# A decoder block on one core: extra jobs behind the attention chain, sigmoids in the pairs, gates stage in place of the last transposes

## Chip, core and metric

One core of a Trainium2 chip runs the whole block. The metric is the device time of one execution in microseconds. A run is compared with the kernel before on the same chip.

## What is computed

A decoder block on 1024 tokens of width 1024, all in float32. The part that matters here:

```python
h = rmsnorm(x) * (1 + sc1) + sh1
proj = h @ w_in                       # q, k, v of 8 forgetting and 12 dilated heads, two gates of 1024
qa, ka = head_rms(...), head_rms(...) # every head's q and k
ya = forgetting_attention(qa, ka, va, log_f)          # 8 heads, causal
yd = dilated groups (three of 4 heads), merged by their softmax denominators
gate_a, gate_b = sigmoid(proj[gate_a]), sigmoid(proj[gate_b])
merged = gate_a * (ya @ w_branch_a) + gate_b * (yd @ w_branch_b)
x = x + g1 * (merged @ w_out)
# then rmsnorm and a mixture of 32 experts, two per token
```

## The kernel before

Every large product is made of three fp32r products: each operand is split into a high part (ScalarE copies it to fp32r) and a low part (VectorE subtracts the high part), and TensorE adds high x high, high x low and low x high into one PSUM bank. `_hi`, `_lo` and `_raw` name the parts; "split" below means these two operations.

Order of the work: h is built; then 15 jobs follow, five of values (`pe_values`) and ten pairs of heads (`pe_pair`, `act_pair`, `dve_pair`), pair number `jp`: 0 to 5 dilated (group g = 0, 1, 2), 6 to 9 forgetting heads ("fox", g < 0). Then come the gates stage (`pe_gates`, `act_gates`, `dve_gates`), the output projection with `w_out`, routing, and the experts. Each engine has one instruction stream written out by hand; nothing overtakes on it, and the engines meet by semaphores.

A pair begins with four projection parts (`proj(n)`, 24 matmuls each). ScalarE squares each part (`square`, L952), TensorE sums the squares per head (`sum_squares`, L839), ScalarE makes the inverse root from it (Ln L961, Exp L964 into `rs_head`), VectorE normalizes (L1064) and both split. Then 16 units u follow. In unit u TensorE turns the probabilities of u (`turn`, L870), multiplies those of u - 1 by the values (`values`, L888), and makes the scores of u + 2 (`scores`, L854). VectorE adds the bias and finds the minimum (`minimum`, L1095), ScalarE takes the exponential (`exps`, L976), the turned block is copied out of PSUM by ScalarE or VectorE in turn (`copies`, probT), and VectorE takes the result out (`result`, L1124 or L1128). In fox pairs `turn_y` (L896) turns finished rows of y at units 6, 10, 14 and behind unit 15, and ScalarE evacuates them (`y_out`, L1050, y_f); both use bank 4, so the values of that unit wait for it.

Extra jobs are woven into the units: splits of the next job's weights (L452, L459) at u = 2, 4, 6, 8; in pairs 0 to 5 two slices of the modulation vector (`pe_ada_bg` L394, `dve_ada_bg` into bg_row); and the gate projection. This is 32 groups of 24 matmuls (`pe_gate`, L589), all into bank 7. `gate_quota` says how many of them follow each unit; u = -1 is what comes before the units (24 in pairs 2 to 5, 12 in most others). When a group is complete ScalarE evacuates it by `Exp(-x)` into `gate_out`, which is `square` or `rs_head` in turn (L607), SP stores it to the HBM scratch `d_gate`, and the next group may begin. Pairs 0 to 5 make four groups, pairs 6 to 9 two.

On ScalarE a unit runs: copies, weight split, (pair 9: y_hi), gate splits and evacuation, y_out, exps(u + 2). On VectorE: copies, weight split, y_lo, gate split, result(u - 1), minimum(u + 2).

The gates stage has eight steps f. Each takes a piece of the branch weights (`g_raw`, 384 KB, two DMAs L1168 and L1169), splits it (L1187, L1191), multiplies it by the turned y (6 tiles k, two halves of 512 tokens: 36 matmuls, shown as L1311), loads the two gate tiles (`g_tmp`, 1024 KB, L1179), finishes the sigmoid with Ln(1 + e) and Exp(-x) (L1198, L1200), multiplies and adds on VectorE (L1259, L1261) and splits the result (m_hi L1204, m_lo L1243). Steps 2 to 5 also split a piece of w_out (L1212, L1221). `g_raw` and `g_tmp` have two buffers; load f + 2 of `g_tmp` waits for m_lo of f. The first step waits for the last transposes of pair 9. SP issues all these loads in one queue, in the order written.

Of the kernel before, what the change touches and what calls it, by code (L numbers as in the profile page):

```python
# [22 lines left out]
ACT = mybir.ActivationFunctionType  # L23
AX = mybir.AxisListType
F32 = mybir.dt.float32
F32R = mybir.dt.float32r
# [4 lines left out]
P = 128  # L31
T = 1024
D = 1024
KT = D // P
# [35 lines left out]
def build(nc, x, c, rel, w_ada, b_ada, n1, w_in, b_f, qg, kg, w_a, w_b, w_out, n2, w_rg, b_rg,  # L70
# [10 lines left out]
    with ctx:  # L81
        def at(name, shape, dt, offset):
            return nc.alloc_sbuf_tensor_at(name, shape, dt, offset=offset)
# [113 lines left out]
        y_lo = [at(f"y_lo{k}", [P, T], F32R, where) for k, where in enumerate(y_at)]  # L197
        y_hi = [at(f"y_hi{k}", [P, T], F32R, RA + (8 + 4 * k) * KB) for k in range(6)]
        gate_out = (square, rs_head)
# [324 lines left out]
        def gate_quota(jp):  # L524

            n = 24 * GATE_GROUPS[jp]
            if jp == 0 or jp == 6:
                ahead, first = 0, 3
            else:
                ahead, first = (24, 0) if group_of_pair(jp) > 0 else (12, 0)  # L530
            out, emitted = {-1: ahead}, ahead
            for u in range(16):
                target = ahead + (n - ahead) * max(u - first + 1, 0) // (16 - first)
                out[u] = min(target - emitted, 24 - emitted % 24)
                emitted += out[u]
            assert emitted == n
            return out
# [3 lines left out]
        for jp in range(10):  # L541
            gate_groups_before.append(done // 24)
            for u in range(-1, 16):
                for n in range(done, done + gate_quotas[jp][u]):
                    if n % 12 == 11:
                        gate_ends.append((jp, u + 1))
                done += gate_quotas[jp][u]
# [17 lines left out]
        gate_at = [0]  # L565
        Y_EARLY, Y_LATE = (4, 5, 0), ((1, 0, T), (2, 0, T), (3, 0, HALF), (3, HALF, T))

# [26 lines left out]

        def act_gate(jp, u):

            act = nc.scalar
            for c, s in gate_splits.get((jp, u), ()):
                act.wait_ge(gw_ld[s], 16 * (c + 1))
                if c:  # L600
                    act.wait_ge(gw_pe, 4 * (c - 1) + 2 + s + 1)
                act.activation(gw_hi[s][:, :, :], gw_raw[s][:, :, :], ACT.Copy).then_inc(gw_hi_ok, 1)
            for n in gate_evs.get((jp, u), ()):
# [3 lines left out]
                act.activation(gate_out[n % 2][:, :], bank[:, 7, :], ACT.Exp, scale=-1.0).then_inc(gate_ev, 1)  # L607

        def dve_gate(jp, u):
# [18 lines left out]
        def sp_gate(sp, jp):  # L628

            if jp in (0, 6):  # L630
                for s in range(2):
                    sp_gate_load(sp, GATE_FOX if jp else 0, s)
            for u in range(17):
                for c, s in gate_splits.get((jp, u), ()):
                    if c + 1 < 2 * KT and c + 1 != GATE_FOX:
                        sp_gate_load(sp, c + 1, s)
                for n in gate_evs.get((jp, u), ()):
                    sp.wait_ge(gate_ev, n + 1)
                    half = n % 2
                    sp.dma_start(d_gate[n // 2, :, half * HALF:(half + 1) * HALF], gate_out[n % 2][:, :]).then_inc(gate_st[n % 2], 16)  # L640
# [176 lines left out]
        def pe_pair(pe, jp, j):  # L817
# [118 lines left out]
            values(15)  # L936
            if g < 0:
                turn_y(3)

        def act_pair(act, jp, j):  # L940
# [80 lines left out]
            root(3)  # L1021
            split(3)
            if not early:
                exps(0)
                exps(1)
            for u in range(16):
                copies(u)
                if u in (2, 4, 6, 8) and j + 1 < len(jobs):
                    act_split(act, j + 1, [u // 2 - 1])
                if jp == 9 and u in (3, 7, 11):  # L1030
                    if u == 3:
                        act.wait_ge(mrg_ev, 2)
                        act.wait_ge(qkT_lo_ok, 40)
                        act.wait_ge(pv_pe, 144)
                        act.wait_ge(yT_ok, 4)
                    act_y_hi(Y_EARLY[u // 4])
                if not (g < 0 and u in (6, 10, 14)):
                    act_gate(jp, u)
                if g < 0 and u in (6, 10, 14):
                    y_out(act, jp, (u - 6) // 4)  # L1040
                    act_gate(jp, u)
                if u + 2 < 16:
                    exps(u + 2)
            act_gate(jp, 16)
            if g < 0:
                y_out(act, jp, 3)

        def y_out(act, jp, n):
# [4 lines left out]
        def dve_pair(dve, jp, j):  # L1053
# [82 lines left out]
            if not early:  # L1136
                norm(3)
                split(3)
            minimum(0)
            minimum(1)  # L1140
            if early:
                norm(3)
                split(3)
            dve_ada_bg(dve, j)
            for u in range(16):
                copies(u)
                if u in (2, 4, 6, 8) and j + 1 < len(jobs):
                    dve_split(dve, j + 1, [u // 2 - 1])
                if jp == 9 and u in (3, 7, 11):
                    dve_y_lo(u // 4, Y_EARLY[u // 4])  # L1150
                dve_gate(jp, u)
                turned = g < 0 and u in (6, 10, 14)
                if u and not turned:
                    result(u - 1)
                if u + 2 < 16:
                    minimum(u + 2)
                if turned:
                    result(u - 1)
            result(15)
            dve_gate(jp, 16)  # L1160
        def at_start(b):
# [31 lines left out]

        def act_sigmoid(f):

            g = g_tmp[f % 2][:, :, :]
            A.wait_ge(gw_ld[f % 2], 16 * 2 * KT + 16 * (f // 2 + 1))
            A.activation(g, g, ACT.Ln, bias=ones[:, 0:1]).then_inc(gate_e, 1)  # L1198
            A.wait_ge(gate_e, 2 * f + 1)
            A.activation(g, g, ACT.Exp, scale=-1.0).then_inc(gate_e, 1)  # L1200

        def act_merged(f):
# [42 lines left out]
        def dve_gates():  # L1245
            g_split_lo(0)
            for n, (k, a, b) in enumerate(Y_LATE):
                dve_y_lo(3 + n, k, a, b)
            for f in range(KT):
                if f:  # L1250
                    dve_merged(f - 1)
                if f + 1 < KT:
                    g_split_lo(f + 1)
                V.wait_ge(gate_e, 2 * f + 2)
                for half in range(2):
# [9 lines left out]

        def pe_gates(f):
            pe = nc.tensor
            pe.wait_ge(g_lo_ok, f + 1)
            for half in range(2):
                t = slice(half * HALF, (half + 1) * HALF)  # L1270
# [397 lines left out]
        def _(sp):  # L1668
# [48 lines left out]

            sp.wait_ge(proj_pe, 40)
            g_load(sp, 0)
            g_load(sp, 1)  # L1720
            gate_load(sp, 0)
            rows_stored(sp)
            sp.wait_ge(min_ok, 160)
            for i, r in enumerate((16, 40)):
                sp.dma_start(gate_row[i][:, :], d_mod[r:r + 8, :].rearrange("a b -> (a b)").partition_broadcast(P)).then_inc(mod_ld, 16)
            w_out_v = w_out.rearrange("(k p) n -> p k n", p=P)
# [5 lines left out]

            sp.wait_ge(qk_pe, 160)
            o_load(0)
            o_load(1)
            gate_load(sp, 1)
            for f in range(2, KT):
# [303 lines left out]
        def _(pe):  # L2041
# [211 lines left out]
```

## Time and profile before

| | us |
|---|---|
| median of three runs | 1957.58 (1951.05 to 1971.13) |
| the profiled execution | 1966.74 |
| its span, first to last instruction | 1964.9 |
| mean granted TensorE clock | 0.920 |

| engine | busy us | share |
|---|---|---|
| TensorE matmul | 1746.7 | 89% |
| TensorE weight load | 1403.2 | 71% |
| VectorE | 1084.5 | 55% |
| ScalarE | 955.8 | 49% |
| GpSimd | 384.6 | 20% |

The chain that ended last runs 63% on TensorE, 10% on VectorE, 10% on DMA and 7% on ScalarE; 8% is issue. Busy times of TensorE are modelled and overlap, so a busy engine may still be slow; the granted clock, in tenths of full speed, stands beside it. An idle time has behind it what ended it.

### The profile page before, as it was taken

How to read it: one execution, taken by the hardware profiler on the slowest of the kernel's cores; microseconds unless marked ns; L12 is line 12 of the kernel's file. 1: busy time of each engine (PE TensorE's matmuls, PEld its weight loads, DVE VectorE, ACT ScalarE, POOL GpSimd, SP SyncE). 2: the span in 40 equal slices, each digit the busy share in tenths (PEclk: the TensorE clock that was granted, in tenths of full speed). 3: DMA queues.
4: the chain of work that ended last, by engine and by line, in shares of the span. 5: the costliest groups of instructions: out<-in, count | busy, mean ns of one | idle time of the engine just before them, and what ended most of it. 6: DMA issues, size and time to landing. Idle time of an engine off the chain costs nothing.

```text
span 1964.9 us, 26198 instructions
## 1 busy us (share of the span) xinstructions
PE 1746.7 (89%) x8542; PEld 1403.2 (71%) x8542; DVE 1084.5 (55%) x1720; ACT 955.8 (49%) x1475; POOL 384.6 (20%) x340
## 2 busy tenths in 40 slices
PE   7779999989999889999998799649999999999970
PEld 1657687768677868787877578637788887788760
DVE  1433322342322344333344554568999999999956
ACT  3332423342333133434344522327888888888841
POOL 0062443144400000000000000011332233233215
PEclk9889998989797989998998999769999999999995
DMA  8033143225110320110004441249999999999946
GB/s 318 22 107 91 60 129 95 90 65 160 44 55 29 115 65 17 54 58 8 27 6 145 150 164 43 108 150 341 368 379 368 368 370 373 381 374 372 371 168 251
DMA packets 157172, 336.99 MB, mean 172 GB/s; under 512 B 19107, under 2 KB 79679, under 8 KB 156452
## 3 DMA queue, kind: packets, MB, share of 16 engines
q1 hardware_dynamic: 141512, 300.78, 43.0%
q0 software_dynamic: 15008, 34.94, 5.1%
q8 instruction: 51, 0.84, 0.2%
q10 hardware_dynamic: 572, 0.19, 0.1%
q14 instruction: 29, 0.24, 0.0%
HBM read 313.66 MB, written 38.96 MB: 179 GB/s over the span
## 4 chain that ended last, share of the span: by engine, by line
PE 63%; DVE 10%; DMA 10%; issue 8%; ACT 7%; SPq 2%; POOL 0%; DVEq 0%; POOLq 0%; ACTq 0%
PE bank L1311 18%; PE bank L654 10%; PE bank L589 10%; DMA e_raw<-in_w 6%; PE bank L675 6%; PE bank L854 5%; PE bank L888 5%; DVE e_lo L1299 3%; PE bank L870 2%; ACT e_hi L1293 2%; DMA g_tmp<-d_gate 2%; PE bank L839 2%; SPq L1676 1%; DMA xt<-in_x 1%; PE bank L2140 1%
## 5 line engine op out<-in xcount | busy, mean ns | idle before, releaser
L1299 DVE TENSOR_TENSOR e_lo<-e_raw,e_hi 128x1024 fp32r<-128x1024 f32 x376 | 444.7, 1223 | 22.0 <-ACT e_hi L1293 20.4
L1293 ACT ACTIVATE e_hi<-e_raw 128x1024 fp32r<-128x1024 f32 x384 | 393.9, 1054 | 93.6 <-DMA e_raw<-in_w 75.8
L1311 PE MATMUL bank<-e_hi,xT_hi 128*128 128x512 f32 x512 | 208.2, 407 | 16.1 <-DVE xT_lo L1371 16.1
L1311 PE MATMUL bank<-e_hi,xT_lo 128*128 128x512 f32 x512 | 201.9, 394 | 0.0
L1311 PE MATMUL bank<-e_lo,xT_hi 128*128 128x512 f32 x512 | 201.1, 393 | 0.0
L1497 POOL COPY idx_now<-slot_tok 128x1 int32 (+1 forms) x32 | 16.1, 504 | 737.9 <-DVE slot_tok L1638 705.8
L654 PE MATMUL bank<-h_hi,qk_hi 128*128 128x512 f32 x320 | 139.7, 437 | 5.6 <-DVE qk_lo L459 5.6
L1311 PEld LDWEIGHTS bank<-e_hi,xT_hi 128*128 128x128 f32 x512 | 97.2, 190 | 47.6 <-issue 21.9
L589 PE MATMUL bank<-h_hi,gw_hi 128*128 128x512 f32 x256 | 120.6, 471 | 10.3 <-ACT rs_head L607 5.5
L654 PE MATMUL bank<-h_hi,qk_lo 128*128 128x512 f32 x320 | 126.9, 397 | 0.0
L654 PE MATMUL bank<-h_lo,qk_hi 128*128 128x512 f32 x320 | 126.7, 396 | 0.0
L589 PE MATMUL bank<-h_lo,gw_hi 128*128 128x512 f32 x256 | 114.9, 449 | 0.0
L1510 POOL COPY dst_now<-slot_dst 128x1 int32 (+1 forms) x32 | 38.9, 1214 | 386.6 <-DVE y_e L1416 386.6
L1311 PEld LDWEIGHTS bank<-e_hi,xT_lo 128*128 128x128 f32 x512 | 97.2, 190 | 21.6
L589 PE MATMUL bank<-h_hi,gw_lo 128*128 128x512 f32 x256 | 112.0, 438 | 0.0
L1311 PEld LDWEIGHTS bank<-e_lo,xT_hi 128*128 128x128 f32 x512 | 97.5, 190 | 18.8
L976 ACT ACTIVATE prob<-prob,rec 128x128 f32<-128x128 f32 (+1 forms) x96 | 43.2, 450 | 138.0 <-DVE rec L1095 137.9
L976 ACT ACTIVATE prob<-prob,nmin 128x128 f32<-128x128 f32 (+7 forms) x64 | 49.6, 775 | 118.2 <-DVE nmin L1095 117.7
L385 POOL TENSOR_TENSOR bg_w<-bg_w,silu_c 128x2048 f32<-128x2048 f32 x16 | 57.6, 3599 | 247.5 <-PE bank L394 200.6
L1311 PE MATMUL bank<-e_hi,aT_hi 128*128 128x512 f32 x256 | 100.5, 393 | 3.3 <-DVE aT_lo L1403 3.3
L1311 PE MATMUL bank<-e_lo,aT_hi 128*128 128x512 f32 x256 | 100.2, 391 | 0.0
L1311 PE MATMUL bank<-e_hi,aT_lo 128*128 128x512 f32 x256 | 100.0, 391 | 0.0
(295 smaller groups left out, 3908.1 us busy)
## 6 DMA issues: line engine op xcount, KB each, us to landing
e_raw<-in_w SPq DMA_DIRECT2D x384, 512.0 KB, 5.5
bg_w<-in_w_ada POOLq DMA_DIRECT2D x16, 1024.0 KB, 5.6
qk_raw<-in_w_in SPq DMA_DIRECT2D x20, 512.0 KB, 8.0
ada_w<-in_w_ada SPq DMA_DIRECT2D x4, 2048.0 KB, 16.6
gw_raw<-in_w_in SPq DMA_DIRECT2D x32, 256.0 KB, 3.0
g_tmp<-d_gate SPq DMA_DIRECT2D x8, 1024.0 KB, 5.0
y_slot<-d_y SPq DMA_DIRECT2D x16, 512.0 KB, 9.5
xt<-in_x SPq DMA_DIRECT2D x4, 1024.0 KB, 18.4
```

Of the source, the lines that this page charges most:

```text
L385: pool.tensor_tensor(out_, a, b, op).then_inc(bg_sum_ok, 1)
L589: mm = pe.matmul(bank[:, 7, :], w[s][:, k, :], h[:, 4 * s + k, t], start=s == 0 and i == 0, stop=s == 1 and i == 11)
L654: mm = nc.tensor.matmul(dst, w[:, k, :], h[:, k, t], start=(k == 0 and n == 0), stop=(k == KT - 1 and n == 2))
L675: mm = nc.tensor.matmul(bank[:, t % 4, 0:ncol], h[:, k, t * P:(t + 1) * P], w[:, k, 0:ncol], start=(n == 0), stop=(n == 3 * KT - 1))
L839: nc.tensor.matmul(bank[:, 4, :], block_ones, square[:, :], start=True, stop=True).then_inc(ss_pe, 1)
L854: mm = nc.tensor.matmul(dst[:, c:c + w], x[0][h, q * P:(q + 1) * P], y[1][h, k0 + c:k0 + c + w], start=n == 0, stop=n == 2 and not diag)
L870: mm = nc.tensor.transpose(bank[:, 5 + G % 2, (b % 4) * P:(b % 4 + 1) * P], prob[u % 3][:, b * P:(b + 1) * P], ident)
L888: mm = nc.tensor.matmul(bank[:, 4, 0:E], probT[u % 2][:, b, :], v, start=(b == 0), stop=(b == kw // P - 1))
L976: nc.scalar.activation(prob[u % 3][:, 0:kw], prob[u % 3][:, 0:kw], ACT.Exp, bias=lo, scale=-1.0, accum_out=su).then_inc(exp_ok, 1)
L1293: A.activation(e_hi[i][:, :, :], e_raw[place % 6][:, :, :], ACT.Copy).then_inc(e_hi_ok, 5 if first and i == 7 else 1)
L1299: V.tensor_tensor(e_lo[i][:, :, :], e_raw[place % 6][:, :, :], e_hi[i][:, :, :].bitcast(F32), ALU.subtract).then_inc(e_lo_ok, 1)
L1311: mm = nc.tensor.matmul(dst, lhs[a], rhs[b], start=first and n == 0, stop=last and n == 2)
```

## The change

- In every unit ScalarE now runs: copies, gate evacuation, y_out, exps(u + 2), and only then weight split, the sigmoid, y_hi and gate splits. VectorE runs copies, result(u - 1), minimum(u + 2) and then the extra jobs of u - 1.
- The sigmoid is finished on `gate_out` inside the pairs: Ln and Exp on 128 x 512, 64 operations; the store waits for it. The gates stage has no Ln and Exp on `g_tmp` (16 operations on 128 x 2048 go).
- In pairs 2 to 5, six of the 24 gate matmuls ahead of the units move before the last sum of squares, the group's evacuation before the first exps, and bg_row before the first minimum.
- In fox pairs unit 14 gets three shares of the quota: 6 matmuls in pairs 7 to 9 (2 before), 9 in pair 6 (4 before), the other units 2 or 3 to 4.
- In pair 9 two more y tiles and the g piece of step 0 are split at units 13 to 15; the first half of step 0 runs before the last transposes, the second half behind them. `y_hi` tiles lie at other places.
- SP issues g pieces 0 and 1 and gate values 0 at unit 8 of pair 9, and gate values 1 ahead of the first two w_out pieces and the gate rows.

```diff
-        y_hi = [at(f"y_hi{k}", [P, T], F32R, RA + (8 + 4 * k) * KB) for k in range(6)]
+        y_hi = [at(f"y_hi{k}", [P, T], F32R, RA + v * KB) for k, v in enumerate((8, 16, 20, 12, 24, 28))]
...
-            out, emitted = {-1: ahead}, ahead
+            here = 6 if ahead == 24 else 0
+            out, emitted = {-2: here, -1: ahead - here}, ahead
+            share = [0 if u < first else 3 if u == 14 and jp >= 6 else 1 for u in range(16)]
             for u in range(16):
-                target = ahead + (n - ahead) * max(u - first + 1, 0) // (16 - first)
+                target = ahead + (n - ahead) * sum(share[:u + 1]) // sum(share)
...
+        def act_gate_sigmoid(jp, u):
+
+            act = nc.scalar
+            for n in gate_evs.get((jp, u), ()):
+                g = gate_out[n % 2][:, :]
+                act.wait_ge(gate_ev, n + 1)
+                act.activation(g, g, ACT.Ln, bias=ones[:, 0:1]).then_inc(gate_e, 1)
+                act.wait_ge(gate_e, 2 * n + 1)
+                act.activation(g, g, ACT.Exp, scale=-1.0).then_inc(gate_e, 1)
...
-            for u in range(17):
+            for u in range(-1, 17):
+                if jp == 9 and u == 8:
+                    sp.wait_ge(proj_pe, 40)
+                    g_load(sp, 0)
+                    g_load(sp, 1)
+                    gate_load(sp, 0)
...
                 for n in gate_evs.get((jp, u), ()):
-                    sp.wait_ge(gate_ev, n + 1)
+                    sp.wait_ge(gate_e, 2 * n + 2)
...
             if not early:
+                pe_gate(jp, -2)
                 sum_squares(3)
...
             for u in range(16):
                 copies(u)
+                act_gate_out(jp, u)
+                if g < 0 and u in (6, 10, 14):
+                    y_out(act, jp, (u - 6) // 4)
+                if u + 2 < 16:
+                    exps(u + 2)
+                if u == 0:
+                    act_gate_sigmoid(jp, -1)
                 if u in (2, 4, 6, 8) and j + 1 < len(jobs):
                     act_split(act, j + 1, [u // 2 - 1])
-                if jp == 9 and u in (3, 7, 11):
+                act_gate_sigmoid(jp, u)
+                if jp == 9 and u in Y_EARLY:
...
+                    act_y_hi(Y_EARLY[u])
+                if jp == 9 and u == 13:
+                    g_split_hi(0)
+                act_gate_split(jp, u)
...
             for u in range(16):
                 copies(u)
-                if u in (2, 4, 6, 8) and j + 1 < len(jobs):
-                    dve_split(dve, j + 1, [u // 2 - 1])
-                if jp == 9 and u in (3, 7, 11):
-                    dve_y_lo(u // 4, Y_EARLY[u // 4])
-                dve_gate(jp, u)
                 turned = g < 0 and u in (6, 10, 14)
                 if u and not turned:
                     result(u - 1)
                 if u + 2 < 16:
                     minimum(u + 2)
+                if u - 1 in (2, 4, 6, 8) and j + 1 < len(jobs):
+                    dve_split(dve, j + 1, [(u - 1) // 2 - 1])
...
+                dve_gate(jp, u - 1)
...
         def act_gates():
-            g_split_hi(0)
             A.wait_ge(pv_pe, 160)
+            A.wait_ge(yT_ok, 14)
+            act_y_hi(3, 0, HALF)
+            g_split_hi(1)
+            y_out(A, 9, 3)
             A.wait_ge(yT_ok, 16)
-            for k, a, b in Y_LATE:
-                act_y_hi(k, a, b)
-            act_sigmoid(0)
+            act_y_hi(3, HALF, T)
             for f in range(KT):
+                if 0 < f < KT - 1:
+                    g_split_hi(f + 1)
                 if f:
                     act_merged(f - 1)
-                if f + 1 < KT:
-                    g_split_hi(f + 1)
-                    act_sigmoid(f + 1)
...
+            sp.wait_ge(qk_pe, 160)
+            gate_load(sp, 1)
+            o_load(0)
+            o_load(1)
             rows_stored(sp)
             sp.wait_ge(min_ok, 160)
...
             pe.wait_ge(min_ok, 160)
+            pe_gates(0, (0,))
             pe.wait_ge(y_ok, 160)
+            for i in range(2):
+                mm = nc.tensor.transpose(bank[:, 4, i * P:(i + 1) * P], y_pair[:, 6 + i, :], ident)
+            mm.then_inc(yT_pe, 1)
+            pe_gates(0, (1,))
             pe.wait_ge(yT_ok, 16)
             pe.wait_ge(gate_ev, 4 * KT)
-            for f in range(KT):
+            for f in range(1, KT):
                 pe_gates(f)
```

## Rows read from the trace of the kernel before

**Rows 1.** windows: us; busy PE, PEld, DVE, ACT, POOL (x count); clock; DMA share; GB/s
```profile
102.00:1056.00 954.00, 891.05 (x4585) 717.64 (x4585) 335.08 (x898) 332.21 (x745) 177.36 (x129) 0.92 0.22 67
190.00:267.00 77.00, 72.69 (x354) 55.59 (x353) 27.79 (x76) 29.34 (x70) 22.50 (x16) 1.00 0.27 80
1056.00:1145.00 89.00, 72.98 (x285) 57.94 (x286) 48.30 (x51) 49.66 (x38) 0.00 (x0) 0.91 0.50 171
```

**Rows 2.** TensorE groups, 102 to 1056 us: busy us, mean ns | idle before, its releasers
```profile
L589 PE MATMUL bank<-h_hi,gw_hi 128*128 128x512 f32 x256 | 120.6, 471 | 10.3 <-ACT rs_head L607 5.5 <-ACT square L607 4.8
...
L870 PE MATMUL bank<-consts,prob 128*128 128x128 f32 x428 | 83.2, 301 | 8.5 <-DVE bg_row L414 6.0 <-ACT prob L976 1.4 <-DVE bg_row L411 1.0
L888 PE MATMUL bank<-v_fox,probT 128*128 128x64 f32 x576 | 79.1, 287 | 10.8 <-DVE y_pair L1124 4.4 <-ACT y_f L1050 4.2 <-ACT probT L991 2.1
...
L888 PE MATMUL bank<-v_dil,probT 128*128 128x64 f32 x280 | 49.6, 291 | 9.4 <-DVE rec L1128 9.2
L839 PE MATMUL bank<-square,consts 128*128 128x512 f32 x80 | 41.6, 602 | 4.6 <-ACT square L952 4.6
```

**Rows 3.** windows inside the pair of 556 to 634 us, columns as in rows 1
```profile
591.00:594.00 3.00, 1.86 (x9) 1.36 (x10) 1.25 (x8) 2.14 (x8) 0.97 (x2) 0.98 0.10 36
594.00:618.00 24.00, 23.17 (x71) 18.26 (x70) 7.24 (x29) 6.98 (x21) 0.00 (x0) 0.51 0.05 17
618.00:634.00 16.00, 16.00 (x83) 12.80 (x84) 5.23 (x27) 5.69 (x20) 0.00 (x0) 1.00 0.05 17
```

**Rows 4.** timeline, TensorE, 590 to 594 us: start, us, operation, idle before
```profile
591.76 0.30 PE L870 MATMUL bank<-consts,prob 128*128 128x128 f32 x1 [1.01 <-DVE bg_row L414]
```

**Rows 5.** the chain that ended last, gates stage: start us, us, what
```profile
1110.11 5.04 DMA g_tmp<-d_gate
...
1119.03 1.05 ACT o_hi L1212
...
1122.49 5.02 DMA g_tmp<-d_gate
```

**Rows 6.** timeline, TensorE, end of the last pair and gates stage
```profile
1051.83 0.44 PE L896 MATMUL bank<-consts,y_pair 128*128 128x128 f32 x2 [0.38 <-DVE y_pair L1124]
1057.06 0.77 PE L1311 MATMUL bank<-y_hi,g_hi 128*128 128x512 f32 x1 [4.78 <-DVE g_lo L1191]
...
1106.00 0.39 PE L1311 MATMUL bank<-y_hi,g_hi 128*128 128x512 f32 x1
1106.22 0.39 PE L1311 MATMUL bank<-y_lo,g_hi 128*128 128x512 f32 x1
...
1145.00 0.39 PE L1311 MATMUL bank<-y_hi,g_hi 128*128 128x512 f32 x1
```

**Rows 7.** issue of a last g piece; landings (KB, us) behind 1110, 1122, 1085
```profile
1123.92 0.90 SPq L1169 DMA_DIRECT2D g_raw<-in_w_branch_b  x1
...
g_raw<-in_w_branch_b SPq DMA_DIRECT2D x1, 128.0 KB, 6.2
...
g_raw<-in_w_branch_b SPq DMA_DIRECT2D x1, 128.0 KB, 7.3
...
g_raw<-in_w_branch_b SPq DMA_DIRECT2D x1, 128.0 KB, 5.2
```

**Rows 8.** operations of ScalarE and VectorE by line: count | busy us, mean ns | idle
```profile
L964 ACT ACTIVATE rs_head<-rs_head 128x512 f32<-128x512 f32 x40 | 25.3, 632 | 1.3
...
L1243 DVE TENSOR_TENSOR m_lo<-g_tmp,m_hi 128x1024 fp32r<-128x1024 f32 x7 | 8.6, 1222 | 14.4 <-ACT m_hi L1204 14.4
...
L1204 ACT ACTIVATE m_hi<-g_tmp 128x1024 fp32r<-128x1024 f32 x7 | 7.3, 1040 | 0.0
...
L1187 ACT ACTIVATE g_hi<-g_raw 128x768 fp32r<-128x768 f32 x7 | 5.8, 828 | 0.0
```

**Rows 9.** a store of gate values between two pairs, and the Ln behind it
```profile
875.32 0.51 SPq L640 DMA_DIRECT2D d_gate<-rs_head  x1
...
d_gate<-rs_head SPq DMA_DIRECT2D x1, 256.0 KB, 3.9
...
883.87 0.69 ACT L961 ACTIVATE rs_head<-bank,eps_col 128x512 f32<-128x512 f32 x1 [2.98 <-PE bank L839]
```

More of the change, by code:

```diff
@@ L542, in build @@
             gate_groups_before.append(done // 24)
-            for u in range(-1, 16):
+            for u in range(-2, 16):
                 for n in range(done, done + gate_quotas[jp][u]):
                     if n % 12 == 11:
-                        gate_ends.append((jp, u + 1))
+                        gate_ends.append((jp, u + 1 if u >= 0 else -1))
                 done += gate_quotas[jp][u]
@@ L565, in build @@
         gate_at = [0]
-        Y_EARLY, Y_LATE = (4, 5, 0), ((1, 0, T), (2, 0, T), (3, 0, HALF), (3, HALF, T))
+        Y_EARLY = {3: 4, 7: 5, 11: 0, 14: 1, 15: 2}
         def act_y_hi(k, a=0, b=T):
@@ L593, in pe_gate, with act_gate_split @@
                 gate_at[0] += 1
-        def act_gate(jp, u):
+        def act_gate_split(jp, u):
             act = nc.scalar
@@ L602, in act_gate, with act_gate_out @@
                 act.activation(gw_hi[s][:, :, :], gw_raw[s][:, :, :], ACT.Copy).then_inc(gw_hi_ok, 1)
+        def act_gate_out(jp, u):
+            act = nc.scalar
             for n in gate_evs.get((jp, u), ()):
@@ L607, in act_gate @@
                 act.activation(gate_out[n % 2][:, :], bank[:, 7, :], ACT.Exp, scale=-1.0).then_inc(gate_ev, 1)
+        def act_gate_sigmoid(jp, u):
+            act = nc.scalar
+            for n in gate_evs.get((jp, u), ()):
[4 more added lines that the diff above has]
+                act.activation(g, g, ACT.Exp, scale=-1.0).then_inc(gate_e, 1)
         def dve_gate(jp, u):
@@ L936, in pe_pair @@
             values(15)
-            if g < 0:
+            if g < 0 and jp < 9:
                 turn_y(3)
@@ L1022, in act_pair @@
             split(3)
+            act_gate_out(jp, -1)
             if not early:
@@ L1035, in act_pair @@
                         act.wait_ge(yT_ok, 4)
[L1036 to L1045, printed above, removed]
+                    elif u == 14:
+                        act.wait_ge(qk_pe, 160)
+                        act.wait_ge(yT_ok, 12)
+                    act_y_hi(Y_EARLY[u])
+                if jp == 9 and u == 13:
+                    g_split_hi(0)
+                act_gate_split(jp, u)
+            act_gate_out(jp, 16)
+            if g < 0 and jp < 9:
                 y_out(act, jp, 3)
+            act_gate_sigmoid(jp, 16)
+            act_gate_split(jp, 16)
         def y_out(act, jp, n):
@@ L1138, in dve_pair @@
                 split(3)
+                dve_ada_bg(dve, j)
             minimum(0)
@@ L1143, in dve_pair @@
                 split(3)
-            dve_ada_bg(dve, j)
+                dve_ada_bg(dve, j)
             for u in range(16):
                 copies(u)
-                if u in (2, 4, 6, 8) and j + 1 < len(jobs):
-                    dve_split(dve, j + 1, [u // 2 - 1])
-                if jp == 9 and u in (3, 7, 11):
-                    dve_y_lo(u // 4, Y_EARLY[u // 4])
-                dve_gate(jp, u)
                 turned = g < 0 and u in (6, 10, 14)
@@ L1156, in dve_pair @@
                     minimum(u + 2)
+                if u - 1 in (2, 4, 6, 8) and j + 1 < len(jobs):
+                    dve_split(dve, j + 1, [(u - 1) // 2 - 1])
+                if jp == 9 and u - 1 in Y_EARLY:
+                    dve_y_lo(min((u - 1) // 4, 3), Y_EARLY[u - 1])
+                if jp == 9 and u - 1 == 13:
+                    g_split_lo(0)
+                dve_gate(jp, u - 1)
                 if turned:
@@ L1159, in dve_pair @@
             result(15)
+            dve_gate(jp, 15)
             dve_gate(jp, 16)
@@ L1192, in g_split_lo @@
                             ALU.subtract).then_inc(g_lo_ok, 1)
[L1194 to L1200, printed above, removed]
         def act_merged(f):
@@ L1245, in dve_gates @@
         def dve_gates():
-            g_split_lo(0)
-            for n, (k, a, b) in enumerate(Y_LATE):
-                dve_y_lo(3 + n, k, a, b)
+            dve_y_lo(4, 2)
+            dve_y_lo(5, 3, 0, HALF)
+            g_split_lo(1)
+            dve_y_lo(6, 3, HALF, T)
             for f in range(KT):
+                if 0 < f < KT - 1:
+                    g_split_lo(f + 1)
                 if f:
                     dve_merged(f - 1)
-                if f + 1 < KT:
-                    g_split_lo(f + 1)
-                V.wait_ge(gate_e, 2 * f + 2)
+                V.wait_ge(gw_ld[f % 2], 16 * 2 * KT + 16 * (f // 2 + 1))
                 for half in range(2):
@@ L1264, in dve_gates, with pe_gates @@
             dve_merged(KT - 1)
-        def pe_gates(f):
+        def pe_gates(f, halves=range(2)):
             pe = nc.tensor
             pe.wait_ge(g_lo_ok, f + 1)
-            for half in range(2):
+            for half in halves:
                 t = slice(half * HALF, (half + 1) * HALF)
@@ L1716, in _ @@
                                  d_cum[16 * p:16 * p + 16, :].rearrange("a b -> (a b)").partition_broadcast(P)).then_inc(cum_io, 16)
[L1718 to L1725, printed above, removed]
             w_out_v = w_out.rearrange("(k p) n -> p k n", p=P)
@@ L1733, in _ @@
             sp.wait_ge(qk_pe, 160)
+            gate_load(sp, 1)
             o_load(0)
             o_load(1)
-            gate_load(sp, 1)
+            rows_stored(sp)
+            sp.wait_ge(min_ok, 160)
+            for i, r in enumerate((16, 40)):
+                sp.dma_start(gate_row[i][:, :], d_mod[r:r + 8, :].rearrange("a b -> (a b)").partition_broadcast(P)).then_inc(mod_ld, 16)
             for f in range(2, KT):
```

## The prediction

> **What bounds the kernel now.** I read the windows by stage first. The expert stage and the output projection, everything behind 1145 us, are not touched by the change. What it touches is the stretch of the ten attention pairs (102 to 1056 us) and the gates stage (1056 to 1145 us). In the first TensorE is busy for 891.1 of 954 us at a mean granted clock of 0.92; ScalarE and VectorE are busy for a third of it, so they matter only by lateness: by what TensorE waits for [rows 1]. TensorE's groups with the idle time before them name that: gate matmuls 10.3 us, values 10.8 and 9.4, transposes 8.5, sums of squares 4.6, in pieces of a microsecond or so [rows 2]. Then the clock. It is either full (2.4 GHz) or half (1.2), so a mean of 0.92 says that about 16% of 954 us, 153 us, ran at half. In the pair of 556 to 634 us it fell right behind 3 us with only 1.86 us of matmul, and stayed at half for 24 us [rows 3]; in those 3 us lies a wait for bg_row of 1.01 us [rows 4]. So a wait can cost more there than its own length.
>
> The gates stage is another case. TensorE has 73.0 us of work in 89 [rows 1], and the chain of waits does not run through it but round a ring of 12.4 us, from one load of gate values at 1110.11 to the next at 1122.49: the load 5.04, Ln and Exp until 1119.03, then the splits of w_out and of the merged tile on ScalarE and VectorE, whose end frees the buffer [rows 5]. For such a step the PE needs only 36 matmuls at a spacing of 0.23 us (1106.00, 1106.22): 8.2 us [rows 6].
>
> **The gates stage, part by part.** It begins sooner. Before, the last values end at 1051.45 (1051.83 less its wait of 0.38) and the first gates matmul starts at 1057.06, after 4.78 us of waiting, with a duration of 0.77 us where 0.39 is usual: half clock [rows 6]. After, the tiles k = 4, 5, 0, 1, 2 and g(0) are split inside pair 9, so the 18 matmuls of half 0 start at 1051.5, last 4.1 us and cover the split of k = 3. Then 0.4 us of transposes; then 18 more, to 1060.1, which cover the evacuation of the last y and its two splits (0.7 each at most, as another 128 x 512 operation [rows 8]). The y and g splits that move into pair 9 (1.04, 1.04 and 0.83 us of ScalarE by tiles of like size [rows 8]) fall in units 13 to 15, where no exps follow; I price them at nothing, and at their sum, 2.9 us, if that cover fails.
>
> The sigmoid leaves the ring. Without Ln and Exp that ring would be shorter than TensorE's 8.2 us, and step f = 7 would end at 1060.1 + 7 x 8.2 = 1117.5. But another ring is next. SP issues, all on one queue, gate values f, a piece of w_out, and g(f + 1). The last g piece is issued at 1123.92, 1.43 us behind gate values at 1122.49, and lands 6.2 to 7.3 us later: 7.6 to 8.7 in all; without a w_out piece between (f = 2, 3) 0.9 + 5.2 = 6.1 [rows 5, 7]. ScalarE then splits g (0.83), the merged tile (1.04), VectorE its low part (1.22), and only this frees the next gate load: 3.3 us with hand-overs [rows 8]. So this ring is 9.4 us long, and with a w_out piece 10.9 to 12.0: more than 8.2. The second buffers give a lead at first. Step by step, with 8.0 for the middle: gate loads f = 2 to 6 leave at 1064.4, 1073.9, 1083.4, 1094.7, 1106.0; g(5), g(6), g(7) are split by 1093.2, 1104.5, 1115.8, for a TensorE that is free at 1092.9, 1101.4, 1112.7. It waits 0.3, 3.1 and 3.1 us. With about 1.3 us more for each of the two longer waits, a restart at half clock as at 1057.06, step 7 ends near 1126 at worst and 1124 at best; I take 1125. It was 1145.2 (the 36 matmuls of the last step end where the row of 1145.00 starts, plus one spacing [rows 6]). **The gates stage gives 20 us**; 27.7 if g never lags, 16 if every load takes the longest time seen.
>
> SP's moved DMAs (g(0), g(1), gate values 0 into pair 9; gate values 1 ahead of the first w_out pieces) carry the same bytes, and what they are moved past (gate rows, w_out) is wanted only 8 us or more later: nothing.
>
> **The pairs, part by part.** ScalarE gains 64 operations of 128 x 512. Exp on such a tile took 0.63 us [rows 8] and Ln hardly more, so a gate group costs 1.3 us and 32 groups 42 us, on an engine with 954 - 332 = 622 us idle there [rows 1]. They stand behind the unit's exps and evacuation. Queued behind them is the probT copy of the next unit, which TensorE wants about a unit later. A unit is some 3.4 us: 77 us of a pair less 96 projections of 0.23, over 16 [rows 1, 6]. Where a weight split and a gate weight split, each as long as that Exp, fall in the same unit, 2.5 us stand ahead of that copy and perhaps 0.8 us shows, in about ten units. I charge 8 us; bounds 0 (all hidden) and 42 (none).
>
> The removals [rows 2]. Gate matmuls behind the evacuation, 10.3 us: it now comes straight behind the copy, in pairs 2 to 5 even ahead of the first exps; I take 8. Values behind rec and y_pair, 9.2 + 4.4: VectorE stood in a split that itself waited for ScalarE; now the result goes first and the split one unit later; 10. Sums of squares behind Square, 4.6: six gate matmuls fill it in the four pairs 2 to 5; 4. Transposes behind bg_row, 7.0: in the same four pairs it moves ahead of the minimum; 4, at 1.01 each [rows 4]. Values behind y_f, 4.2: the quota of unit 14 rises from 2 matmuls to 6, which puts 4 x 0.23 = 0.9 us of work into each of three waits; 2.7. Together 28.7, less the 8 charged: **20 us**. The low parts of gate weights come a unit later, but 12 matmuls, some 2.7 units, lie between such a split and its use; nothing, and 0.9 us a group (one unit's quota) if they were late.
>
> The clock gives a third term. The half-clock stretch ran 71 matmuls in 24 us, the full-clock one behind it 83 in 16: 2.96 and 5.19 per us [rows 3]. At the higher rate the 71 take 13.7 us, so that one drop cost 10.3, and all 153 us are worth 66. The drop at 594 us follows waits that the change removes. But nothing here promises that no other stretch turns thin, and the bursts of 2.5 us on ScalarE make new ones. **I take 12 us**, one such drop and a little; bounds +15 (new drops) and -45.
>
> The gate stores leave 1.3 us later, and the Ln of the next pair overwrites the same tile. Issued at 875.32, one landed 3.9 us later, at 879.2; the Ln starts at 883.87, so 4.6 us of room become 3.3 [rows 9]. The row says 0 us. The Trainium skill (Perfetto Trace Analysis, DMA Instruction — HWDGE) says that a DMA reports completion only when its write is confirmed, and that this can take surprisingly long where the target is HBM, as here. By the rule a store might eat the 3.3 us and the sum would grow by what lies beyond, once a pair; this trace shows 3.9 us.
>
> **The sum.** The profiled execution took 1966.74 us, its span 1964.9, the median shown is 1957.58. The terms are differences, so I take them off the median: 1957.6 - 20 - 20 - 12 = 1905.6, **1906 us** (off the profiled execution, 1914.7).
>
> **The rivals.** (A) As above, 1906, own range 1888 to 1922; 0.5. (B) The pairs give nothing: TensorE waits a unit later for what it no longer waits for here, since ScalarE's 42 us eat it. Only the gates stage is left: 1957.6 - 20 = 1938. For it: short waits in many places are easily replaced. Against: most of them are waits behind an engine that was itself waiting. 0.15. (C) The clock holds through most of the pairs: 1957.6 - 20 - 20 - 40 = 1878. For it: the pair of 190 to 267 us runs at 1.00 throughout [rows 1]. 0.2. (D) The gates stage keeps rings of 12 us from its first step because the loads collide, and gains little but its earlier start: 10 instead of 20, 1916. 0.09. (E) Slower: the sigmoid ahead of the next copy makes ScalarE the pace-maker of the units. It decides once the unhidden part of a group passes (20 + 28.7) / 32 = 1.5 us, more than its own 1.3, so it needs the clock too: 42 us shown, 34 more than charged, no clock gain, and a drop more in each of three pairs: 1906 + 34 + 12 + 31 = 1983. 0.04. (F) Gate stores late by 2 us beyond the room in nine pairs: 1906 + 18 = 1924. 0.02.
>
> **Range and chances.** 1880 to 1938 takes in A, D, F and half of B and of C: 0.5 + 0.09 + 0.02 + 0.17 = 0.78. 1% of the time, 19.6 us, about what a measurement of this kernel can tell from no change, lies at 1938: faster by more holds A, C, D, F and a third of B, 0.86; within 1% the rest of B and a little of E, 0.11; slower by more 0.03.
>
> **What would show it.** Gates: from TensorE's first matmul on y to its first on w_out 74 us, not 88; no Ln there; waits for g_lo of some 3 us at steps 6 and 7, none at 1 to 4. Pairs: no wait for bg_row or Square in pairs 2 to 5; y_f below 0.5 us a time; new waits for probT from ScalarE, below 8 us in all; mean clock 0.94 over 102 to 1051 us. The prediction is wrong if the idle sum of the groups of [rows 2] is unchanged, or if step 7 of the gates ends before 1120 or after 1132.

## The result and the profile after

The kernel after takes 1875.48 us (1873.42 to 1885.45), the one before 1959.74 in the same comparison: a ratio of 0.958, 95% interval 0.953 to 0.963. That is 84 us faster where 52 were forecast, and below the range, which ended at 1880. The profiled execution took 1885.45 us, the longest of the kernel's four in this comparison; its span is 1882.0 at a mean clock of 0.946.

Windows of the kernel after, columns as in [rows 1]:

```profile
102.00:985.00 883.00, 846.38 (x4584) 685.42 (x4585) 351.72 (x898) 372.93 (x809) 181.53 (x129) 0.97 0.24 73
985.00:1059.00 74.00, 67.85 (x289) 54.43 (x288) 48.49 (x51) 18.06 (x22) 0.00 (x0) 0.98 0.58 193
```

The stretch of the pairs ends at 984.8 instead of 1051.45, the gates stage at 1059.6 instead of 1145.2: the pairs gave 66.6 us, the gates stage 19.0 (93.8 to 74.8 us), and what follows is 2.8 us longer; in the runs below, which do not touch it, it takes 817 to 823 us, so that is within what executions differ by. In the pairs TensorE's idle time fell from 58.9 us (949.45 of window less 890.60 busy, both up to 1051.45) to 36.6 (882.8 less 846.18, up to 984.8), 22 less. The granted clock rose from 0.92 to 0.97. Summed over the trace's record of the clock, TensorE ran at half (1.2 GHz) for 154 us of this stretch before, in 15 pieces, and for 61 after, in 6.

TensorE's groups with their idle time, against [rows 2]:

```profile
L675 PE MATMUL bank<-h_hi,qk_hi 128*128 128x512 f32 x320 | 140.4, 439 | 8.4 <-DVE qk_lo L459 8.4
...
L591 PE MATMUL bank<-h_hi,gw_hi 128*128 128x512 f32 x256 | 112.3, 439 | 5.0 <-DVE gw_lo L630 2.3 <-ACT rs_head L613 1.5 <-ACT square L613 0.9
...
L891 PE MATMUL bank<-consts,prob 128*128 128x128 f32 x428 | 76.6, 283 | 8.4 <-DVE bg_row L414 4.3 <-ACT prob L998 4.0
L909 PE MATMUL bank<-v_fox,probT 128*128 128x64 f32 x576 | 74.0, 275 | 4.1 <-ACT probT L1013 2.1 <-ACT y_f L1082 1.9
...
L909 PE MATMUL bank<-v_dil,probT 128*128 128x64 f32 x280 | 43.9, 266 | 1.9 <-DVE rec L1160 1.9
L860 PE MATMUL bank<-square,consts 128*128 128x512 f32 x80 | 41.2, 596 | 0.4 <-ACT square L974 0.4
```

Square is down from 4.6 to 0.4 us, values from 20.2 to 6.0, gate matmuls from 10.3 to 5.0. The transposes still wait 8.4: what bg_row gave, ScalarE's exps (prob, 4.0) took. And gw_lo, which I had at nothing, shows 2.3. A wait that no list of mine had grew: the first projections of the pairs wait 8.4 us in all for the low part of their weights (qk_lo). The same row before:

```profile
L654 PE MATMUL bank<-h_hi,qk_hi 128*128 128x512 f32 x320 | 139.7, 437 | 5.6 <-DVE qk_lo L459 5.6
```

Both longer ones stand behind a job of values, at the start of pairs 2 and 4 (3.4 and 3.1 us, 2.0 and 1.5 before).

The time from the first projection of one pair to the next, read off the timelines of TensorE (value jobs lie in pairs 1, 3, 5; the last column ends with the first gates matmul):

| pair | 0 | 1 | 2 | 3 | 4 | 5 | 6 | 7 | 8 | 9 | gates stage |
|---|---|---|---|---|---|---|---|---|---|---|---|
| before | 88.5 | 101.1 | 82.8 | 103.3 | 78.3 | 133.1 | 93.4 | 91.3 | 91.2 | 91.3 | 88.6 |
| after | 84.2 | 99.4 | 70.1 | 101.8 | 66.5 | 120.5 | 93.5 | 82.1 | 82.1 | 82.2 | 74.8 |
| start edits undone | 80.8 | 99.3 | 76.9 | 102.7 | 67.9 | 125.2 | 93.8 | 82.1 | 82.0 | 82.2 | 74.4 |
| unit order undone | 88.7 | 103.0 | 73.5 | 97.3 | 79.0 | 121.8 | 95.8 | 90.4 | 84.5 | 89.9 | 74.5 |

How far one execution speaks for a kernel can be read from run 4 below, which changes nothing in the pairs: there they take 877.3 us, with 51 us at half clock, and here 882.2 with 61. A difference of some 10 us of half clock between two profiled executions, or of 6 us in a single pair, can come without any edit.

The gates stage, the chain that ended last of the kernel after:

```profile
989.13 9.00 DMA g_raw<-in_w_branch_b
...
1002.37 5.45 DMA g_raw<-in_w_branch_b
...
1007.84 0.86 ACT g_hi L1223
...
1008.72 0.96 DVE g_lo L1227
1009.68 1.23 DVE m_lo L1271
...
1010.93 0.37 SPq L1215
...
1011.85 5.33 DMA g_raw<-in_w_branch_b
...
1042.15 0.86 SPq L1752
...
1043.56 5.82 DMA g_raw<-in_w_branch_b
...
1051.30 23.87 PE bank L1340 x104
```

It is the second ring, step by step as the prediction had it: g lands, is split on both engines, the low part of the merged tile follows, SP issues the next gate values (L1215) and g behind it. The gate loads leave at 1001.24, 1010.93, 1020.28, 1031.10, 1041.74: rings of 9.7, 9.4, 10.8 and 10.6 us. The first g piece of it took 9.0 us (989.13), behind the gate rows and w_out. (The last row runs on past the gates stage, into the first matmuls on w_out.)

### The profile page after: what moved, and what is told of

The parts are those of the page before. It is cut to its first block, busy times and chain, and to the rows that moved or that the text cites. A ratio compares the mean times of both kernels' runs of the same rounds, so it can differ in the third digit from the quotient of the medians.

```text
span 1882.0 us, 26248 instructions
## 1 busy us (share of the span) xinstructions
PE 1697.3 (90%) x8542; PEld 1367.1 (73%) x8542; DVE 1101.5 (59%) x1720; ACT 966.5 (51%) x1523; POOL 388.5 (21%) x340
## 4 chain that ended last, share of the span: by engine, by line
PE 62%; DMA 11%; DVE 10%; issue 8%; ACT 7%; SPq 1%; POOL 0%; DVEq 0%; ACTq 0%; POOLq 0%
PE bank L1340 15%; PE bank L675 12%; PE bank L591 9%; DMA e_raw<-in_w 8%; PE bank L696 6%; PE bank L875 5%; PE bank L909 5%; DVE e_lo L1328 3%; ACT e_hi L1322 3%; PE bank L891 2%; DMA g_raw<-in_w_branch_b 2%; PE bank L860 2%; PE bank L2081 2%; DVE xT_lo L1400 1%; PE bank L2170 1%
## 5 line engine op out<-in xcount | busy, mean ns | idle before, releaser
L1526 POOL COPY idx_now<-slot_tok 128x1 int32 (+1 forms) x32 | 16.4, 513 | 687.1 <-DVE slot_tok L1667 654.9
L1340 PEld LDWEIGHTS bank<-e_hi,xT_hi 128*128 128x128 f32 x512 | 97.3, 190 | 49.3 <-issue 23.6
L591 PE MATMUL bank<-h_hi,gw_hi 128*128 128x512 f32 x256 | 112.3, 439 | 5.0 <-DVE gw_lo L630 2.3
L591 PE MATMUL bank<-h_lo,gw_hi 128*128 128x512 f32 x256 | 108.5, 424 | 0.0
L591 PE MATMUL bank<-h_hi,gw_lo 128*128 128x512 f32 x256 | 105.4, 412 | 0.0
L696 PE MATMUL bank<-v_hi,h_hi 128*128 128x256 f32 (+1 forms) x320 | 92.3, 288 | 9.1 <-DVE h_lo L751 7.5
## 6 DMA issues: line engine op xcount, KB each, us to landing
xt<-in_x SPq DMA_DIRECT2D x4, 1024.0 KB, 18.3
```

What stands on the lines that cost most here:

```text
L591: mm = pe.matmul(bank[:, 7, :], w[s][:, k, :], h[:, 4 * s + k, t], start=s == 0 and i == 0, stop=s == 1 and i == 11)
L696: mm = nc.tensor.matmul(bank[:, t % 4, 0:ncol], h[:, k, t * P:(t + 1) * P], w[:, k, 0:ncol], start=(n == 0), stop=(n == 3 * KT - 1))
L1340: mm = nc.tensor.matmul(dst, lhs[a], rhs[b], start=first and n == 0, stop=last and n == 2)
```

## Experiments

**1. The edits at the start of pairs 2 to 5 undone.**

```diff
-            here = 6 if ahead == 24 else 0
+            here = 0
...
-                        gate_ends.append((jp, u + 1 if u >= 0 else -1))
+                        gate_ends.append((jp, u + 1 if u >= -1 else -1))
...
             if not early:
                 norm(3)
                 split(3)
-                dve_ada_bg(dve, j)
             minimum(0)
             minimum(1)
             if early:
                 norm(3)
                 split(3)
-                dve_ada_bg(dve, j)
+            dve_ada_bg(dve, j)
```

> The changed kernel with the three edits at the start of pairs 2 to 5 undone: no gate matmuls ahead of the last sum of squares, bg_row behind the first two minimums, the first group's evacuation in unit 0. Clock theory: the waits come back (4 x 1.0 for Square, 4 x 1.0 for bg_row, about 4 x 0.35 for the evacuation, 9 us of idle) and, since thin stretches return, the half-clock time over the pairs grows from 61 us by 40 us or more, worth 0.43 us each: 26 us or more slower than the changed kernel, about 1901 us. Rival, unit order: the clock is held by the new order inside the units; only the 9 us return, half-clock time stays within 15 us of 61, about 1885 us.

1893.78 us, ratio 0.964 (0.961 to 0.968). The gates stage starts at 996.6, 11.8 us later than in the kernel after. The waits are back:

```profile
L891 PE MATMUL bank<-consts,prob 128*128 128x128 f32 x428 | 77.3, 284 | 7.5 <-DVE bg_row L414 6.0 <-DVE bg_row L411 1.0 <-ACT prob L998 0.4
...
L860 PE MATMUL bank<-square,consts 128*128 128x512 f32 x80 | 41.6, 602 | 4.4 <-ACT square L974 4.4
```

But in the profiled execution half clock came to 68 us, 7 more, not 40 more. So the drops at the start of the units, which I had tied to these waits, do not hang on them alone: before, pairs 2 to 5 had 86 us at half clock, in the kernel after 21, and with the waits back they have 34. The 40 us of the clock theory did not come. But the rival did not hold clean either: the median is 18.3 us above that of the kernel after, between the two forecasts, and worked out from the mean clock of each execution, as 2 x (1 - clock) x span, half clock over the whole kernel is 216 us on the mean against 198, 18 more and just beyond the rival's 15.

**2. The order inside the units undone, on both engines.**

```diff
                 copies(u)
-                act_gate_out(jp, u)
-                if g < 0 and u in (6, 10, 14):
-                    y_out(act, jp, (u - 6) // 4)
-                if u + 2 < 16:
-                    exps(u + 2)
-                if u == 0:
-                    act_gate_sigmoid(jp, -1)
                 if u in (2, 4, 6, 8) and j + 1 < len(jobs):
                     act_split(act, j + 1, [u // 2 - 1])
-                act_gate_sigmoid(jp, u)
...
+                if g < 0 and u in (6, 10, 14):
+                    y_out(act, jp, (u - 6) // 4)
                 act_gate_split(jp, u)
+                act_gate_out(jp, u)
+                if u + 2 < 16:
+                    exps(u + 2)
+                if u == 0:
+                    act_gate_sigmoid(jp, -1)
+                act_gate_sigmoid(jp, u)
```

On VectorE the extra jobs of unit u stand ahead of result(u - 1) and minimum(u + 2) again.

> The changed kernel with the order inside a unit as before on ScalarE and VectorE (extra jobs ahead of exps, result and minimum; y_out behind the y split), everything else kept. Clock theory: the waits for rec, y_pair and the evacuation return, 12 to 18 us of idle, and the half-clock time in the middle of the pairs grows by 20 to 50 us (9 to 21 us of time): about 1875 + 30 = 1905 us. Rival, start edits: the unit order is worth little, below 10 us in all, about 1883 us.

1917.56 us, ratio 0.977 (0.972 to 0.982): 42 us of the 84 are gone. The gates stage starts at 1025.7, 40.9 us late. The waits named in the forecast are back, and half clock is 115 us, 54 more:

```profile
PE bank L909 <- DVE rec L1160: 8.6, 9, 2.4
PE bank L591 <- ACT rs_head L613: 7.1, 6, 1.5
...
PE bank L909 <- DVE y_pair L1156: 5.1, 7, 1.3
```

The idle time in the pairs grew by 12 us, as forecast; the clock fell for a little longer than the 20 to 50 us of the forecast, and the time is 13 us above its 1905. Windows of its pairs 7 and 8, the same program twice but for the next job's weights:

```profile
761.00:851.00 90.00, 87.32 (x463) 70.40 (x462) 33.09 (x90) 37.22 (x76) 0.00 (x0) 0.92 0.12 36
851.00:936.00 85.00, 82.11 (x467) 65.83 (x468) 32.97 (x91) 37.10 (x76) 0.00 (x0) 1.00 0.11 35
```

Pair 7 takes 90.4 us with 13.7 us at half clock, pair 8 84.5 with none: 5.9 us for 13.7, 0.43 a microsecond, the price that [rows 3] gave. Pair 8 against 82.1 in the kernel after, both at full clock, is what the waits cost by themselves: 2.4 us a pair. So of the 8.4 us that pair 7 lost, 5.9 came by the clock. Over all pairs 54 us at half clock, at 0.43 each, make 23 us, beside the 12 us of idle time.

**3. The sigmoid back in the gates stage**, on 128 x 2048 tiles, none in the pairs.

```diff
...
+            act_sigmoid(0)
             for f in range(KT):
-                if 0 < f < KT - 1:
-                    g_split_hi(f + 1)
                 if f:
                     act_merged(f - 1)
+                if 0 < f < KT - 1:
+                    g_split_hi(f + 1)
+                if f + 1 < KT:
+                    act_sigmoid(f + 1)
...
```

> The changed kernel with Ln and Exp done on the loaded 128 x 2048 gate tiles in the gates stage, as before, and none in the pairs. Ring theory: the gates stage (first matmul on y to first on w_out) goes from 74.8 back to about 88 us (steps of 12.4), less the prefetched start: 86 to 92; the pairs win back what the 64 operations on ScalarE cost there, 0 to 8 us. Together 1875 + 8 to + 17. Rival, order of the gates stage: the shorter stage comes from the earlier start and the loads moved forward, not from the sigmoid; then it stays at 75 to 80 us.

1889.44 us, ratio 0.963 (0.959 to 0.966). The stage takes 85.8 us (981.5 to 1067.2), its ring is 12.2 to 12.3 us long again (gate loads at 1009.14, 1021.41, 1033.59), and the pairs end 3.4 us sooner, at the same 61 us of half clock. So the sigmoid in the pairs costs 3.4 us there and is worth 11.0 in the stage. The 3.4 us show where the forecast did not look, not behind probT (2.1 us with the sigmoid and without) but behind the next job's weights, 8.4 us in the kernel after and here

```profile
PE bank L672 <- DVE qk_lo L459: 5.4, 3, 2.0
```

Run 2, which keeps the sigmoid but splits the weights ahead of the unit's own work again, has 5.4 as well: it takes both, the sigmoid and the later place of the splits. In the kernel after, one of them is this long:

```profile
L621 ACT ACTIVATE rs_head<-rs_head,ones 128x512 f32<-128x512 f32 x16 | 11.5, 716 | 0.2
...
L623 ACT ACTIVATE rs_head<-rs_head 128x512 f32<-128x512 f32 x16 | 10.1, 632 | 0.5
```

1.35 us a group, 43 us in all, of which 3.4 show.

**4. The g loads one step earlier.**

```diff
+            g_load(sp, 2)
+            g_load(sp, 3)
             for f in range(2, KT):
-                g_load(sp, f)
                 gate_load(sp, f)
+                if f + 2 < KT:
+                    g_load(sp, f + 2)
                 if f >= 4:
                     o_load(f - 2)
```

> The changed kernel with one edit on SP: the branch weight pieces g(f) are issued two steps ahead, in front of w_out's piece and right behind the gate load of f - 2, instead of behind the gate load and w_out piece of f - 1. Ring theory: the ring g load, g split, m_lo, gate load (9.4 to 10.8 us a step) is cut; TensorE sets the pace with 8.2 us a step and the gates stage goes from 74.8 to 66.5 to 68 us: 7 to 8 us faster than the changed kernel, about 1868 us. Rival, bandwidth: the same 1.9 MB a step have to pass, g values now delay the gate loads, and the stage stays at 73 to 76 us.

1866.12 us, ratio 0.951 (0.947 to 0.955). The stage takes 65.7 us (983.5 to 1049.2), TensorE waits nowhere in it, and the clock stays up:

```profile
983.00:1049.00 66.00, 66.00 (x297) 54.70 (x296) 49.50 (x52) 19.49 (x23) 0.00 (x0) 1.00 0.66 217
```

The gate loads of its later steps leave at 1013.66, 1021.82 and 1029.98, 8.16 us apart: 36 matmuls of 0.227. That is the stage at TensorE's pace, so the ring was the limit and not the bytes. The last g piece lands 5.2 to 5.3 us after its issue in front of w_out, and took 5.8 to 6.3 behind it. The Trainium skill (DMA: Bandwidth & Descriptors, Queues, rings and completion order) says that an issuing queue's descriptors are taken in ring order on each DMA engine; by that rule the g piece's descriptors come up only behind those of a w_out piece issued ahead of it. This trace agrees, with at least 0.5 us more for a piece behind w_out.

**5. The unit order undone on ScalarE alone.** The diff is that of run 2 without VectorE's part.

> The changed kernel with the order inside a unit undone on ScalarE alone; VectorE keeps result and minimum ahead of the extra jobs. Both undone cost 41 us up to the first matmul of the gates stage. ScalarE theory: exps behind a weight split and a gate evacuation is what made units thin; 25 us or more of the 41 come back. VectorE theory: the result that stood behind a split waiting for ScalarE is what counts, so 15 us or less come back.

1888.37 us, ratio 0.964 (0.960 to 0.968). The gates stage starts at 990.8, 6.0 us late, at 65 us of half clock: the 15 us or less of the VectorE theory. By the medians it costs 12.9 us, where both together cost 42.1. So 29 to 35 of some 41 us need the order on VectorE undone too; whether that alone would cost them is open, as it was not tried. What comes back here is the wait of gate matmuls for rs_head, from 1.5 us to

```profile
PE bank L591 <- ACT rs_head L613: 6.3, 5, 1.5
```

and waits for rec and y_pair stay away.

**6. The quota of unit 14 even again** (`3 if u == 14 and jp >= 6` to 1), a single execution.

> The changed kernel with the gate quota spread evenly over the units of the fox pairs (2 or 3 matmuls at unit 14 instead of 6 or 9). Both theories expect the wait for y_f at unit 14 back: 0.9 us in each of four pairs. Clock theory: that makes the stretch of units 14 and 15 thin enough for a drop of 3.4 us now and then, 1.5 us each: pairs 7 to 9 at 82.9 to 84.5 us instead of 82.1. Rival: 83.0 each, no drop.

1886.20 us. Pairs 7 and 8 take 83.1 and 83.0 us, 1.0 more each and at full clock, as the rival said. Pair 9 takes 88.6 and falls to half clock at 973.0, for 13.7 us. One execution does not tell whether that drop belongs to the edit.

**7. Work in place of a wait, in the kernel before.** The change is not in this one.

```diff
+                if jp >= 7 and u == 8:
+                    for _ in range(4):
+                        nc.tensor.matmul(dst[:, 0:min(HALF, kw)], qkT_hi[0][h, q * P:(q + 1) * P],
+                                         qkT_hi[1][h, k0:k0 + min(HALF, kw)], start=True, stop=True)
                 for c in range(0, kw, HALF):
```

> The kernel before with four extra matmuls of 64 x 512 in each of pairs 7, 8 and 9, ahead of the scores of unit 8, where TensorE then waits 0.6 to 1.1 us for the gate evacuation; their result is overwritten by the real scores. Clock theory: work in place of the wait keeps the clock up, pairs 7 and 8 lose their half-clock stretch of 10 to 14 us and go from 91.3 to about 86 us each in spite of more work. Rival, the clock falls by the whole thin neighbourhood and not by this wait: the drop stays, the pairs stay at 91.3 or grow by up to 0.9 us.

Windows of pairs 7 and 8: first of the kernel before, then of this one:

```profile
783.00:874.00 91.00, 87.63 (x464) 71.28 (x464) 32.80 (x90) 34.71 (x72) 0.00 (x0) 0.92 0.12 35
874.00:965.00 91.00, 87.34 (x464) 70.73 (x464) 33.12 (x90) 34.72 (x72) 0.00 (x0) 0.92 0.10 33
```

```profile
789.00:874.00 85.00, 82.23 (x468) 66.02 (x467) 32.70 (x91) 34.60 (x72) 0.00 (x0) 1.00 0.12 38
874.00:959.00 85.00, 82.39 (x468) 66.20 (x468) 32.74 (x90) 34.60 (x72) 0.00 (x0) 1.00 0.11 35
```

Four matmuls more, and each pair is 6 us shorter. The wait behind them shrinks only from 1.12 to 0.22 us; the rest is the clock. Pair 9 shows the other face: its clock, up before until its last units, fell for 13.7 us from 999.0, and it took 95.8 us instead of 91.3. Nor does a drop follow its wait one for one. In the kernel before pair 7 had a second drop, of 3.4 us at 866.9, behind a wait for y_f of 1.28 us; here the wait stands as before and the drop is gone. The drop of pair 9 comes behind a wait for y_pair of 1.08 us that the kernel before has too, without a drop. And pairs 0 and 1, where nothing was edited, took 3.2 and 4.6 us longer than in the trace of the kernel before, with 20 us more at half clock. So the forecast held in pairs 7 and 8, in one execution of each kernel. The whole comes to 1957.49, ratio 0.997 (0.994 to 1.000): less than the 7.7 us that the three pairs would give together, and not contrary to them.

**8. The best version**: run 4, and in pairs 0 and 1 bg_row ahead of the last normalization.

```diff
             if early:
+                dve_ada_bg(dve, j)
                 norm(3)
                 split(3)
-                dve_ada_bg(dve, j)
```

> The version with g pieces issued two steps ahead, and in pairs 0 and 1 bg_row taken ahead of the last normalization on VectorE (there it stands in the wait for the inverse root). Wait theory: the wait of the first transposes for bg_row, 4.3 us in the two pairs, goes; 2 to 4 us faster than 1866. Rival: bg_row delays the last normalization and the first scores behind it, no gain (1864 to 1869).

1862.67 us, ratio 0.9495 (0.947 to 0.952); run 4 had 0.9505. The wait for bg_row is gone (2.8 us in run 4), but gw_lo shows 4.0 us and probT 3.0, where run 4 had 3.0 and 2.1. The gates stage starts at 981.9, 1.6 us before run 4's. Whether the edit helps is not settled; the version beats both kernels.

**9. Run 8 with a filler in pair 6.**

```diff
+                if jp == 6 and u == 1:
+                    pe.wait_ge(min_ok, 16 * jp + 2)
+                    for _ in range(8):
+                        nc.tensor.matmul(bank[:, 2, :], qkT_hi[0][E:2 * E, 0:P],
+                                         qkT_hi[1][E:2 * E, 0:HALF], start=True, stop=True)
```

> The best version so far (e8) with eight extra matmuls of 64 x 512 in pair 6 ahead of the first values, where TensorE waits 2.1 us for the first turned block and the clock then stays at half for 10 to 20 us; their result is overwritten. Clock theory: 1.8 us of work in a wait of 2.1 keeps the clock up, pair 6 goes from 95.5 (92 to 93 in other runs) to 86 to 89 us, the whole to 1855 to 1859. Rival: the stretch behind it is thin by its own (blocks of 128 to 256 columns, no gate matmuls), the drop stays and pair 6 stays at 92 to 96.

1864.63 us, ratio 0.9496 (0.946 to 0.953), and pair 6 takes 93.9:

```profile
661.00:665.00 4.00, 3.54 (x17) 2.36 (x16) 2.35 (x8) 2.21 (x7) 0.00 (x0) 1.00 0.10 30
665.00:682.00 17.00, 16.99 (x57) 12.96 (x57) 7.68 (x24) 6.33 (x16) 0.00 (x0) 0.50 0.13 32
```

The wait of 2.1 us is gone, only one of 0.40 us for prob stands at 665, and the clock falls all the same, for 17 us. The rival held: here the filler did not help, and what would is open. Pair 6 kept 16 to 26 us of half clock in every version with the change, and pair 0 kept 13 to 26.

## Why the prediction missed, by its own steps

**The gates stage: right in size and mechanism.** 20 us forecast, 19.0 measured. Its ring (9.4, and 10.9 to 12.0 with a w_out piece) came at 9.4 to 9.7 and 10.6 to 10.8. TensorE waits there 6.2 us for g_lo, 6.5 forecast, but in steps 4 to 7 (0.9, 2.4, 0.6, 2.3 us) and not 3 us in each of the last two. The ring's first gate load left 16.4 us behind the last values and not 12.9, as the first g piece, behind w_out and the gate rows, took 9.0 us; the rings behind it were a little shorter than forecast. Run 3 shows the sigmoid as the cause, run 4 that the g loads are the next limit. The half-clock restarts I had added twice came once (3.4 us).

**The removed waits: right in size, 22 us against 20.** Of the parts, values gave 14.2 us (12.7 forecast with y_f), gate matmuls 5.3 (8), Square 4.2 (4). bg_row gave 2.7 and not 4, nearly all of it given back by prob. What I charged for the sigmoid was 8, as a wait for probT; run 3 has 3.4, as a wait for qk_lo. The low parts of gate weights were not free: 2.3. So the total is close in part by luck: the removals gave 26 of the 28.7 us forecast, and waits that the forecast did not name (qk_lo, prob) took 5 of the 8 us that it had charged elsewhere.

**The clock is the step that failed**: "I take 12 us, one such drop and a little". Half clock fell by 93 us, at 0.43 each 40 us; the difference of 28 makes up nearly the whole miss of 32. The price per microsecond was right (runs 2 and 7). What was wrong was to count one drop as won, where 15 pieces of half clock became 6. Undoing the order in the units brings 54 of the 93 us back (run 2), undoing the start edits 7 (run 1, no more than executions differ by); the other 32 come back in neither run alone, and what took them away is open. Rival C had the size of it, 40 us, at 1878, with a chance of 0.2. I gave it 40 us and little weight because I tied the drops to the waits just ahead of them, for which the profile showed two or three places. Run 1 speaks against that for most of the half clock in pairs 2 to 5, run 7 for it in pairs 7 and 8, though not for each drop, and run 9 against it in pair 6. What the runs support is weaker: with less waiting all along the pairs the drops became rarer, and the single wait that counts cannot be read off. Why the clock falls at one such place and not at another stays open.

**Rival B** (waits only move) is excluded by the idle sum, **D** (rings of 12 us) by the chain, **E** (ScalarE as pace-maker) by the result and run 3. **F** did not show: no store is in the list of TensorE's waits or of ScalarE's in the pairs. Some 4 us of the 66.6 in the pairs are in neither term; I leave them open.

## What to carry to other kernels

On an in-order engine put what the next unit needs first and the extra jobs behind it, and let an extra job that waits for another engine come one unit later; here that was worth some 41 us, 29 to 35 of which go only when VectorE's order is undone as well. Where the matmul engine runs at half clock for a sixth of a stretch, price the clock as a term of its own, with a range up to all of it, because here a change that thinned the waits out everywhere gave 40 us by the clock and 22 by the waits themselves. And when a long operation leaves a ring, write down the next ring at once, with the loads in their order of issue: moving one issue forward gave another 9 us.

## What was not expected of the hardware

More work made a stretch faster: four more matmuls a pair, 91.3 to 85.2 us (run 7). The same instructions but for the next job's weights took 90.4 and 84.5 us in two neighbouring pairs of one execution (run 2), with much the same idle time; what differed is 13.7 us at half clock. And the same wait, of 1.1 to 1.3 us, stood ahead of a drop in one execution and not in another (run 7).
